# State products ahead of two q chunks on VectorE, and matmuls without a reader in three pauses of TensorE, in the even layer of a hybrid decoder step

## The chip, the core and the metric

The kernel runs on one core of a Trainium2 chip. The metric is the device time of one execution in microseconds (us). The time before is the median of three runs, 1298.27 us (1297.93 to 1298.41).

## What is computed

The reference is one inference step of a two-layer decoder for a prompt of 512 positions and a sample group of 8 x 4 positions, all float32, with D_MODEL 1024. Layer 0 is the even layer, and the change lies in it alone:

```
proj = h @ w_in                        # 1024 -> 512 q, 128 k, 128 v, 512 u
q = rope_partial(rmsnorm(q, g_q), pos) # 8 heads of 64
k = rope_partial(rmsnorm(k, g_k), pos) # 2 heads of 64
attn = banded_attention(q, k, v, sinks)       # window 128, learned sinks
x  = einsum(u, b);  s = scan(lambda, x)       # S5: complex diagonal state, 32 groups x 64
y  = einsum(s, c) + d_skip * u
g  = gelu(y);  ssm = g * sigmoid(g @ w_glu + b_glu)
out = concat(attn, ssm) @ w_out
```

Layer 1 is an mLSTM layer, and each layer ends in a SwiGLU FFN. The prompt's and the sample's outputs, the keys and values, and all final states are returned.

## The kernel before

Each engine has its own program, written out by hand in one function per engine (`pe`, `act`, `dve`, `pool`, `sp`), and they meet at semaphores that are named in `S[...]`. The order of work on an engine is the order of the text. Activations lie transposed, with 544 columns (512 of the prompt, 32 of the sample), and each weight panel of 1024 x 128 is split into a high and a low part, so that one product becomes three matmuls in a format that streams fast (`panel`, L785, two halves of 272 columns).

The even layer goes through ten input panels: four of u, then k, v and four of q. `NORMED = (4, 0, 1, 2, 3)` numbers k as n = 0 and the q chunks 0 to 3 as n = 1 to 4. For each n:

- `head_sums(n)` and `swapped(n)` on TensorE (L891 to L900) leave the heads' sums of squares in bank 4, and the chunk with its rotary halves exchanged in bank 7 (and a corner of bank 4);
- `rotated(n)` on VectorE (L1570, L1571) multiplies that by the sines into `B.sq`;
- `rope(n)` on VectorE (L1578, L1583) multiplies the chunk by the cosines and adds `B.sq`.

`norm` (L1564, L1566) turns the sums of squares of all q heads into inverse norms; ScalarE takes their root (L1299) and then loads the table for its exponentials (L1312).

The S5 part runs beside it. `increments(0..5)` on TensorE (L867) need the rows of u that a DMA brings back from a scratch tensor (`u_in`). VectorE turns them, scans them (L1643), and makes the states by two products and one sum for each of the real and imaginary part (L1647 to L1664): `h[0]` at L1654, `h[1]` at L1664, with one shared temporary `t`. `outputs(0)` on TensorE (L1016, L1022) waits for both.

Behind the panels stands a loop over eight attention units u (four row blocks for q chunks 0 and 1, then four for 2 and 3). On TensorE a unit is: `outputs(u)` for u < 4 (`cached_keys` for 4, `gated(u-5)` from 5 on, L1060), `transposes(u)` of the probabilities (L990), `output_columns(u)` (L1031), `scores(u+2)` (L973, L978), `values(u)` (L1000), and at u = 4 `states` (L1046, L1048). VectorE makes maxima and row scales (`maxima`, L1672 on), divides the probabilities (`normed`, L1713), and empties banks (`take_outputs`, L1740; `take_probs`, L1725; `take_columns`, L1746). ScalarE makes the exponentials (`exps`, L1312) and the other half of the copies (`take_outputs`, L1350). Transposes write banks 4 and 7, so `transposes(0)` can only run when `rotated(4)` and `norm` have read them.

Of the kernel before, what the change touches and what calls it, by code (L numbers as in the profile page):

```python
# [15 lines left out]
P = 128  # L16
D = 1024
DC = D // P
LP = 512
NB, NT = 8, 4  # L20
LS = NB * NT
T = LP + LS
# [560 lines left out]
def phase_even(K, block):  # L583
# [183 lines left out]
    def _(pe):  # L767
        def panel(p, k0=0, k1=DC, a=(K.xh, K.xl), before=None, order=range(DC)):
            s, i = p % 2, p // 2
            if k0 == 0:  # L770
                pe.wait_ge(K.lo_ready[s], g.n[s] + i + 1)
                if p in (1, 2):
                    pe.wait_ge(sem("resid_prompt"), DC)
                    pe.wait_ge(sem("resid_sample"), DC)
                elif p:
                    taken(pe, {3: 0, 4: 1, EVEN_OUT: EVEN_OUT - 1, EVEN_OUT + 1: EVEN_OUT - 2}.get(p, p - 2))
            b = acc_bank(p)
            for n in range(k0, k1):
                k = order[n]
                if before is not None:  # L780
                    before(k)
                for w, x, start, stop in ((K.whi, a[0], n == 0, False), (K.whi, a[1], False, False),
                                          (K.wlo, a[0], False, n == DC - 1)):
                    for h in range(2):
                        ins = pe.matmul(ps[:, b + h, 0:HT], w[s][:, k, :], x[:, k, h * HT:(h + 1) * HT],  # L785
                                        start=start, stop=stop)
            if k1 == DC:
                ins.then_inc(K.panel_done[s], 1)
# [67 lines left out]
        def increments(n):  # L856

            x, (j0, j1) = n // 3, PORTIONS[n % 3]
            if n == 0:
                pe.wait_ge(S["u_in"], 16 * SUB)  # L860
                pe.wait_ge(S["e"], 8)
            if n >= 2:
                pe.wait_ge(S["xsb"], 2 * (n - 1))
            for j in range(j0, j1):
                for two in range(2):
                    hp = slice(two * S5P, (two + 1) * S5P)
                    ins = pe.matmul(ps[hp, 5 + n % 2, (j - j0) * NS:(j - j0 + 1) * NS], E[x][:, j, hp], U[:, 2 * j + two, NB:NB + NS],  # L867
                                    start=True, stop=True)
            ins.then_inc(S["xpe"], 1)
# [90 lines left out]
            ins = pe.transpose(ps[:, 6, x * P:(x + 1) * P], B.h_nat[x][:], K.ident)  # L960
        ins.then_inc(S["h_t"], 1)
        panel(9, 3)

        def scores(u):
            i, hh = units[u]
# [76 lines left out]
        def states():  # L1042

            pe.wait_ge(S["kc"], 2)
            pe.wait_ge(S["fin"], 4)
            pe.transpose(ps[0:32, 5, 0:P], B.fin_p[:].rearrange("p x j -> p (x j)"), K.ident)  # L1046
            for x in range(2):
                ins = pe.transpose(ps[:, 6, x * P:(x + 1) * P], B.fin_s[x][:].rearrange("p b j -> p (b j)"), K.ident)  # L1048
            ins.then_inc(S["fin_t"], 1)
# [68 lines left out]
        pe.wait_ge(S["rs"], 4)  # L1118
        head_sums(4)
        swapped(4)  # L1120
        pe.wait_ge(S["rs"], 5)
        pe.wait_ge(S["ms"], 3)
        for u in range(8):
            if u < 4:
                outputs(u)
            elif u == 4:
                cached_keys()
            else:
                gated(u - 5)
            transposes(u)  # L1130
            if u < 4:
                output_columns(u)
            if u == 2:
                pe.wait_ge(S["rope"], 5)
            if u < 6:
                scores(u + 2)
            if u == 7:
                sample_scores(0)
            values(u)
            if u == 4:  # L1140
                states()
        gated(3)
        sample_scores(1)
        pe.wait_ge(S["ex"], 9)
# [256 lines left out]
    def _(dve):  # L1401
# [161 lines left out]
        def norm(src, rws, cs, k):  # L1563
            dve.tensor_scalar(B.inv[rws, cs], src, 1.0 / HD, EPS, ALU.mult, ALU.add).then_inc(S["ms"], 1)  # L1564
            dve.wait_ge(S["ms"], k)
            dve.reciprocal(B.inv[rws, cs], B.inv[rws, cs]).then_inc(S["rc"], 1)  # L1566

        def rotated(n):
            dve.wait_ge(S["swap"], n + 1)
            dve.tensor_tensor(B.sq[:, 0:LP], ps[:, 7, :], sin[:, 0:LP], ALU.mult)  # L1570
            dve.tensor_tensor(B.sq[:, LP:T], ps[:, 4, swapped_sample(n)], sin[:, LP:T], ALU.mult).then_inc(S["rs"], 1)  # L1571
        def rope(n):

            c = NORMED[n]
            dve.wait_ge(S["sq"], n + 1)
            if n:
                dve.wait_ge(S["cosg"], 2)
                dve.tensor_tensor(proj[:, c, :], proj[:, c, :], B.cos_q[:], ALU.mult).then_inc(S["qc"], 1)  # L1578
            else:
                dve.scalar_tensor_tensor(proj[:, c, :], proj[:, c, :], B.g_qk[:, 1:2], cos, ALU.mult, ALU.mult).then_inc(S["qc"], 1)  # L1580
            dve.wait_ge(S["qc"], n + 1)
            dve.wait_ge(S["rs"], n + 1)
            dve.tensor_tensor(proj[:, c, :], proj[:, c, :], B.sq[:], ALU.add).then_inc(S["rope"], 1)  # L1583
        rotated(0)
        rope(0)
        norm(ps[:, 4, 0:8], slice(0, P), slice(0, 8), 1)
# [59 lines left out]
        h = [H[x][:, :, NB + 1:NB + 1 + NSUB] for x in range(2)]  # L1646
        st(dve.tensor_tensor(R[0][:], X[0][:], rot[0][:], ALU.mult), sr)  # L1647
        rotated(3)
        rope(3)
        st(dve.tensor_tensor(t, X[1][:], rot[1][:], ALU.mult), sr)  # L1650
        st(dve.tensor_tensor(R[1][:], X[1][:], rot[0][:], ALU.mult), sr)
        st.sync()
        dve.wait_ge(S["ktp"], 1)
        dve.tensor_tensor(h[0], R[0][:], t, ALU.subtract).then_inc(S["h"], 1)  # L1654
        rotated(4)
        rope(4)
        dve.wait_ge(S["h"], 1)
        st(dve.tensor_tensor(t, X[0][:], rot[1][:], ALU.mult), sr)
        st(dve.memset(H[0][:, :, NB:NB + 1], 0.0), S["hz"])
        st(dve.memset(H[1][:, :, NB:NB + 1], 0.0), S["hz"])  # L1660
        dve.wait_ge(S["ssq"], 5)
        norm(ps[:, 4, 8:42], slice(0, P), slice(8, 42), 3)
        st.sync()
        dve.tensor_tensor(h[1], R[1][:], t, ALU.add).then_inc(S["h"], 1)  # L1664

        def maxima(u):
            if u < 8:
# [105 lines left out]
        maxima(0)  # L1773
        maxima(1)
        normed(0)
        for u in range(8):
            if u < 4:
                take_outputs(u)
            elif u == 4:
                dve.wait_ge(S["kct"], 1)  # L1780
                for x in range(2):
                    dve.tensor_copy(B.kc[:, 4 * x:4 * x + 4, :].rearrange("p b w -> p (b w)"), ps[:, 5 + x, :]).then_inc(S["kc"], 1)
            if u >= 5:
                glu_out(u - 5)
            take_probs(u)
            if u < 4:
                take_columns(u)
            if u < 6:
                maxima(u + 2)
            if u == 7:  # L1790
                maxima(8)
            low_out(u)
            if u == 4:
                dve.wait_ge(S["fin_t"], 1)
                dve.tensor_copy(B.t8[0:32].rearrange("p j b -> p (j b)"), ps[0:32, 5, 0:P]).then_inc(S["fin_sb"], 1)
                for x in range(2):
                    dve.tensor_copy(B.h_nat[x][:], ps[:, 6, x * P:(x + 1) * P]).then_inc(S["fin_sb"], 1)
            if u < 7:
                normed(u + 1)
            if u == 0:  # L1800
                finals()
            if u >= 5:
                low_s5(u - 5)
            if u in (4, 5):
                split_lo_of(dve, 6 + u)
# [1935 lines left out]
```

## Time and profile before

| what | value |
|---|---|
| median of three runs | 1298.27 us |
| the profiled execution, own time | 1296.65 us |
| its span | 1294.8 us |
| TensorE matmuls busy | 1252.6 us, 97% of the span, 9754 instructions |
| VectorE busy | 885.6 us, 68% |
| ScalarE busy | 583.3 us, 45% |
| GpSimd busy | 149.8 us, 12% |
| mean granted TensorE clock | 0.99 |

The span runs from the first to the last instruction of the profiled execution; its own time is 1.85 us longer. Busy shares are averages over the whole span, of which the even layer's attention and S5 part is only about a tenth (some 66 to 225 us from the start). A granted clock of 1.00 is 2.4 GHz and 0.50 is 1.2 GHz. In the rows below, a number in brackets with an arrow is the time an engine stood idle before an instruction, and what ended it.

### The profile page before, as it was taken

How to read it: one execution, taken by the hardware profiler on the slowest of the kernel's cores; microseconds unless marked ns; L12 is line 12 of the kernel's file. 1: busy time of each engine (PE TensorE's matmuls, PEld its weight loads, DVE VectorE, ACT ScalarE, POOL GpSimd, SP SyncE). 2: the span in 40 equal slices, each digit the busy share in tenths (PEclk: the TensorE clock that was granted, in tenths of full speed). 3: DMA queues.
4: the chain of work that ended last, by engine and by line, in shares of the span. 5: the costliest groups of instructions: out<-in, count | busy, mean ns of one | idle time of the engine just before them, and what ended most of it. 6: DMA issues, size and time to landing. Idle time of an engine off the chain costs nothing. (4 is left out here: it accounts for less than half of the span.)

```text
span 1294.8 us, 23950 instructions
## 1 busy us (share of the span) xinstructions
PE 1252.6 (97%) x9754; PEld 1203.5 (93%) x9754; DVE 885.6 (68%) x1362; ACT 583.3 (45%) x1050; POOL 149.8 (12%) x154
## 2 busy tenths in 40 slices
PE   7997989999999999999999999999999999999998
PEld 6986757999999999999999999999999999999998
DVE  5899674779847874786864444386798478747853
ACT  6432453245524653464434345642355246534542
POOL 3970000510000000002500000015100000000000
PEclk9999999999999999999999999999999999999999
DMA  7457010332232324232342122124523323242323
GB/s 186 118 72 148 18 56 1 99 115 81 81 116 77 104 74 122 82 99 68 86 131 66 52 68 64 56 66 115 147 71 91 112 77 104 76 126 82 98 69 100
DMA packets 235365, 115.69 MB, mean 89 GB/s; under 512 B 35124, under 2 KB 233224, under 8 KB 235224
## 3 DMA queue, kind: packets, MB, share of 16 engines
q1 hardware_dynamic: 232840, 113.46, 31.9%
q10 hardware_dynamic: 2416, 0.70, 0.4%
q8 instruction: 78, 1.28, 0.4%
q14 instruction: 31, 0.25, 0.1%
HBM read 107.77 MB, written 7.38 MB: 89 GB/s over the span
## 5 line engine op out<-in xcount | busy, mean ns | idle before, releaser
L2193 PE MATMUL ps<-ff_xh,ff_h 128*128 128x272 f32 x720 | 208.3, 289 | 3.6 <-ACT ff_a L2593 2.8
L2194 PE MATMUL ps<-ff_xl,ff_h 128*128 128x272 f32 x720 | 208.7, 290 | 0.0
L2195 PE MATMUL ps<-ff_xh,ff_l 128*128 128x272 f32 x720 | 207.7, 288 | 0.0
L2193 PEld LDWEIGHTS ps<-ff_xh,ff_h 128*128 128x128 f32 x720 | 135.7, 188 | 5.3 <-issue 3.9
L2195 PEld LDWEIGHTS ps<-ff_xh,ff_l 128*128 128x128 f32 x720 | 135.6, 188 | 0.0
L2194 PEld LDWEIGHTS ps<-ff_xl,ff_h 128*128 128x128 f32 x720 | 135.2, 188 | 0.0
L2090 DVE TENSOR_TENSOR wlo<-wraw,whi 128x1024 fp32r<-128x1024 f32 (+1 forms) x60 | 74.0, 1233 | 26.6 <-ACT whi L2085 26.2
L3006 PE MATMUL ps<-xh,whi 128*128 128x272 f32 x400 | 87.1, 299 | 0.0
L2085 ACT CAST whi<-wraw 128x1024 fp32r<-128x1024 f32 (+1 forms) x60 | 59.9, 998 | 60.0 <-PE ps L2195 59.4
L2193 PE MATMUL ps<-ff_xh,ff_tails 128*128 128x272 f32 x288 | 83.2, 289 | 0.0
L2194 PE MATMUL ps<-ff_xl,ff_tails 128*128 128x272 f32 x288 | 83.1, 289 | 0.0
L2195 PE MATMUL ps<-ff_xh,ff_tails 128*128 128x272 f32 x288 | 82.8, 288 | 0.0
L3006 PE MATMUL ps<-xh,wlo 128*128 128x272 f32 x400 | 82.6, 288 | 0.0
L3006 PE MATMUL ps<-xl,whi 128*128 128x272 f32 x400 | 82.5, 288 | 0.0
L2509 DVE TENSOR_TENSOR ff_low<-ff_low,resid 128x544 f32<-128x544 f32 x32 | 23.2, 726 | 84.0 <-ACT ff_low L2720 84.0
L2193 PE MATMUL ps<-xh,whi 128*128 128x272 f32 x256 | 74.5, 291 | 0.0
L2195 PE MATMUL ps<-xh,wlo 128*128 128x272 f32 x256 | 74.1, 289 | 0.0
L2194 PE MATMUL ps<-xl,whi 128*128 128x272 f32 x256 | 73.8, 288 | 0.0
L2719 ACT COPY ff_low<-ps 128x184 f32<-128x184 f32 x32 | 10.0, 313 | 125.1 <-PE ps L2234 125.1
L3006 PEld LDWEIGHTS ps<-xh,whi 128*128 128x128 f32 x400 | 62.8, 189 | 2.2 <-issue 0.7
L2231 PE MATMUL ps<-hx_a,whi 128*128 128x364 f32 x256 | 63.2, 327 | 0.0
L2231 PE MATMUL ps<-hx_b,whi 128*128 128x364 f32 x256 | 63.2, 327 | 0.0
(629 smaller groups left out, 3524.8 us busy)
## 6 DMA issues: line engine op xcount, KB each, us to landing
ff_raw<-in_w_up SPq DMA_DIRECT2D x72, 256.0 KB, 3.3
ff_raw<-in_w_gate SPq DMA_DIRECT2D x72, 256.0 KB, 4.2
wraw<-in_w_down SPq DMA_DIRECT2D x64, 256.0 KB, 3.0
wraw<-in_w_in_odd SPq DMA_DIRECT2D x48, 256.0 KB, 3.0
wraw<-in_w_down SPq DMA_DIRECT2D x32, 192.0 KB, 2.6
wraw<-in_w_in_even SPq DMA_DIRECT2D x20, 256.0 KB, 4.6
wraw<-in_w_gate SPq DMA_DIRECT2D x16, 256.0 KB, 3.1
wraw<-in_w_up SPq DMA_DIRECT2D x16, 256.0 KB, 3.1
```

What stands on the lines that cost most here:

```text
L2085: act.copy(K.whi[s][:, 0:kc(q), :], K.wraw[s][:, 0:kc(q), :]).then_inc(K.hi_ready[s], 1)
L2090: dve.tensor_tensor(K.wlo[s][:, 0:kc(q), :], K.wraw[s][:, 0:kc(q), :], K.whi[s][:, 0:kc(q), :].bitcast(F32), ALU.subtract).then_inc(K.lo_r ...
L2193: pe.matmul(out, hi, xh, start=first, stop=False, skip_group_check=onto)
L2194: pe.matmul(out, hi, xl, start=False, stop=False, skip_group_check=onto)
L2195: return pe.matmul(out, lo, xh, start=False, stop=last, skip_group_check=onto)
L2231: pe.matmul(ps[:, 2 * s + h, 0:WIDE], K.whi[s][:, k, :], x[:, h * WIDE:(h + 1) * WIDE], start=first, stop=False)
L2509: dve.tensor_tensor(low[s][:], low[s][:], x, ALU.add).then_inc(low_added[s], 1)
L2719: act.copy(low[s][:, 0:2 * LOW].rearrange("p (a t) -> p a t", a=2), ps[:, 2 * s:2 * s + 2, HT:WIDE]).then_inc(low_taken[s], 1)
L3006: ins = pe.matmul(ps[:, 2 * s + h, 0:HT], w[s][:, k, :], a[:, k, h * HT:(h + 1) * HT], start=start, stop=stop)
```

## The change

On VectorE, `rope(3)` and `rope(4)` move behind the first three steps of the attention loop's work: `rope(3)` behind `normed(0)`, `rope(4)` behind `take_columns(0)`. `rotated(4)` and `norm` move behind `h[1]`. As `rope(3)` now runs after `rotated(4)`, the latter writes a buffer of its own (`K.sq`). On TensorE, matmuls into a bank that nobody reads stand in three places: 10 ahead of `increments(0)`, 13 ahead of `outputs(0)`, 10 behind `states`. The wait for `rotated(4)` and `norm` moves from ahead of `outputs(0)` to behind it.

```diff
             if n == 0:
+                pe.wait_ge(S["e"], 8)
+                for _ in range(10):
+                    pe.matmul(ps[:, 5, :], K.whi[0][:, 0, :], K.xh[:, 0, 0:LP], start=True, stop=True)
                 pe.wait_ge(S["u_in"], 16 * SUB)
-                pe.wait_ge(S["e"], 8)
...
+        def keep_clock(bank, n):
+
+            for _ in range(n):
+                pe.matmul(ps[:, bank, :].rearrange("p (c k) -> p c k", c=2), B.identr[:],
+                          B.band[:].unsqueeze(1).broadcast_to([P, 2, 2 * P]), start=True, stop=True)
...
         swapped(4)
-        pe.wait_ge(S["rs"], 5)
-        pe.wait_ge(S["ms"], 3)
+        pe.wait_ge(S["h0"], 2)
+        pe.wait_ge(S["ktc"], 1)
+        keep_clock(5, 13)
         for u in range(8):
             if u < 4:
                 outputs(u)
+                if u == 0:
+                    pe.wait_ge(S["rs"], 5)
+                    pe.wait_ge(S["ms"], 3)
...
             if u == 4:
                 states()
+                keep_clock(7, 10)
...
+        turned = (B.sq, K.sq)
+
         def rotated(n):
             dve.wait_ge(S["swap"], n + 1)
-            dve.tensor_tensor(B.sq[:, 0:LP], ps[:, 7, :], sin[:, 0:LP], ALU.mult)
-            dve.tensor_tensor(B.sq[:, LP:T], ps[:, 4, swapped_sample(n)], sin[:, LP:T], ALU.mult).then_inc(S["rs"], 1)
+            t = turned[n == 4]
+            dve.tensor_tensor(t[:, 0:LP], ps[:, 7, :], sin[:, 0:LP], ALU.mult)
+            dve.tensor_tensor(t[:, LP:T], ps[:, 4, swapped_sample(n)], sin[:, LP:T], ALU.mult).then_inc(S["rs"], 1)
...
         rotated(3)
-        rope(3)
         st(dve.tensor_tensor(t, X[1][:], rot[1][:], ALU.mult), sr)
         st(dve.tensor_tensor(R[1][:], X[1][:], rot[0][:], ALU.mult), sr)
         st.sync()
         dve.wait_ge(S["ktp"], 1)
         dve.tensor_tensor(h[0], R[0][:], t, ALU.subtract).then_inc(S["h"], 1)
-        rotated(4)
-        rope(4)
         dve.wait_ge(S["h"], 1)
         st(dve.tensor_tensor(t, X[0][:], rot[1][:], ALU.mult), sr)
...
+        st.sync()
+        dve.tensor_tensor(h[1], R[1][:], t, ALU.add).then_inc(S["h"], 1)
+        rotated(4)
         dve.wait_ge(S["ssq"], 5)
         norm(ps[:, 4, 8:42], slice(0, P), slice(8, 42), 3)
-        st.sync()
-        dve.tensor_tensor(h[1], R[1][:], t, ALU.add).then_inc(S["h"], 1)
...
         normed(0)
+        rope(3)
         for u in range(8):
...
             if u < 4:
                 take_columns(u)
+            if u == 0:
+                rope(4)
```

On VectorE, from `h[0]` on, the program stood like this before (`s_h_r`, `s_h_i` are `h[0]`, `h[1]`; `s_tp` is the temporary `t`; `at_sq` is `B.sq`; `ev_proj` the projected chunks):

```order
L1654 TENSOR_TENSOR s_h_r<-s_r_r,s_tp 128x16x64
L1570 TENSOR_TENSOR at_sq<-ps,cst 128x512
L1571 TENSOR_TENSOR at_sq<-ps,cst 128x32
L1578 TENSOR_TENSOR ev_proj<-ev_proj,at_cos_q 128x544
L1583 TENSOR_TENSOR ev_proj<-ev_proj,at_sq 128x544
L1658 TENSOR_TENSOR s_tp<-s_x_r,s_rot_i 128x1024
L1659 MEMSET s_h_r 128x16
L1660 MEMSET s_h_i 128x16
L1564 TENSOR_SCALAR at_inv<-ps 128x34
L1566 RECIPROCAL at_inv<-at_inv 128x34
L1664 TENSOR_TENSOR s_h_i<-s_r_i,s_tp 128x16x64
```

and stands like this now:

```order
L1670 TENSOR_TENSOR s_h_r<-s_r_r,s_tp 128x16x64
L1672 TENSOR_TENSOR s_tp<-s_x_r,s_rot_i 128x1024
L1673 MEMSET s_h_r 128x16
L1674 MEMSET s_h_i 128x16
L1676 TENSOR_TENSOR s_h_i<-s_r_i,s_tp 128x16x64
L1586 TENSOR_TENSOR sq<-ps,cst 128x512
L1587 TENSOR_TENSOR sq<-ps,cst 128x32
L1577 TENSOR_SCALAR at_inv<-ps 128x34
L1579 RECIPROCAL at_inv<-at_inv 128x34
```

The chain to `h[1]` has lost the four instructions of `rotated(4)` and `rope(4)` and the two of `norm`; two instructions of `rope(3)`, ahead of this piece, are gone from it too. `rotated(4)` and `norm` stand behind `h[1]`.

Also on VectorE, at the head of the attention loop, the program now reads as follows, from the division of unit 0's probabilities (`at_p_148`) to the first maximum of unit 2 (`s_y` and `s_up` are the S5 outputs before and after their transposition, `at_pt` the transposed probabilities):

```order
L1728 TENSOR_TENSOR at_p_148<-at_p_148,at_den 128x4x128
L1595 TENSOR_TENSOR ev_proj<-ev_proj,at_cos_q 128x544
L1600 TENSOR_TENSOR ev_proj<-ev_proj,at_sq 128x544
L1755 COPY s_y_134<-ps 72x4x8x16
L1740 COPY at_pt_152<-ps 128x256
L1761 COPY s_up_130<-ps 128x512
L1762 COPY s_up_130<-ps 128x32
L1595 TENSOR_TENSOR ev_proj<-ev_proj,at_cos_q 128x544
L1600 TENSOR_TENSOR ev_proj<-ev_proj,sq 128x544
L1687 TENSOR_REDUCE at_mx<-ps 128x2 x2
```

The two pairs on `ev_proj` are new here; without them the rows are those of before.

## Rows read from the trace of the kernel before

**Rows 1.** Windows of TensorE: us, length, busy (instructions), granted clock, DMA share, GB/s
```profile
75.30:78.70 3.40, 3.40 (x35) 0.50 0.14 31
123.10:129.90 6.80, 3.31 (x16) 0.50 0.72 269
143.60:146.90 3.30, 3.30 (x14) 0.50 0.00 0
170.90:174.20 3.30, 3.17 (x7) 0.50 0.18 48
205.10:208.40 3.30, 3.30 (x17) 0.50 0.00 0
208.50:1293.00 1084.50, 1074.54 (x8378) 1.00 0.31 89
49.00:53.00 4.00, 4.00 (x34) 1.00 0.73 197
```

**Rows 2.** Timeline of TensorE: start us, us, line, operands, count, [idle before <-releaser]
```profile
75.01 1.72 PE L867 MATMUL ps<-s_u,s_e_r 128*64 128x72 f32 x28 [2.63 <-DMA s_u<-u_scratch]
...
126.59 3.56 PE L1016 MATMUL ps<-s_g,s_u 128*72 128x128 f32 x16 [6.96 <-DVE s_h_i L1664]
...
131.98 0.65 PE L990 MATMUL ps<-cst,at_p 128*128 128x128 f32 x4
133.15 0.72 PE L1031 MATMUL ps<-cst,s_y 72*128 72x72 f32 x8 [0.52 <-ACT s_y L1350]
...
142.69 0.69 PE L1031 MATMUL ps<-cst,s_y 72*128 72x72 f32 x8 [1.84 <-DVE s_y L1740]
...
147.48 1.97 PE L1016 MATMUL ps<-s_g,s_u 128*72 128x128 f32 x16
...
171.03 5.51 PE L1060 MATMUL ps<-s_up,s_wg 128*128 128x272 f32 x16 [2.67 <-DVE s_h_nat_i L1797]
...
179.89 3.93 PE L1060 MATMUL ps<-s_up,s_wg 128*128 128x272 f32 x16
```

**Rows 3.** Timeline of VectorE, from the S5 factors to the maxima of unit 2
```profile
90.58 2.06 DVE L1600 TENSOR_TENSOR s_f_r<-s_f_r,s_f_tmp 128x1152 f32<-128x1152 f32 x1
...
121.35 0.68 DVE L1570 TENSOR_TENSOR at_sq<-ps,cst 128x512 f32<-128x512 f32 x1
...
122.05 0.71 DVE L1578 TENSOR_TENSOR ev_proj<-ev_proj,at_cos_q 128x544 f32<-128x544 f32 x1
...
123.44 1.22 DVE L1658 TENSOR_TENSOR s_tp<-s_x_r,s_rot_i 128x1024 f32<-128x1024 f32 x1
...
124.62 0.17 DVE L1564 TENSOR_SCALAR at_inv<-ps 128x34 f32<-128x34 f32 x1
...
125.11 1.16 DVE L1664 TENSOR_TENSOR s_h_i<-s_r_i,s_tp 128x1024 f32<-128x1024 f32 x1
...
129.82 0.69 DVE L1713 TENSOR_TENSOR at_p<-at_p,at_den 128x512 f32<-128x512 f32 x1
...
135.50 1.29 DVE L1672 TENSOR_REDUCE at_mx<-ps 128x2 f32<-128x512 f32 x2 [0.80 <-PE ps L978]
```

**Rows 4.** Timeline of ScalarE, from the root of the norms to unit 0's first exponential
```profile
125.22 0.23 ACT L1299 ACTIVATE at_inv<-at_inv 128x34 f32<-128x34 f32 x1 [9.98 <-DVE at_inv L1566]
125.47 1.28 ACT L1312 ACT_TABLE_LOAD   x1
127.42 0.46 ACT L1312 ACTIVATE at_p<-ps,at_nm,at_inv 128x128 f32<-128x128 f32 x1 [0.67 <-DVE at_nm L1695]
```

**Rows 5.** Timeline of TensorE at `scores(1)`: the two matmuls of the form that `keep_clock` issues
```profile
115.52 0.48 PE L973 MATMUL ps<-at_band,at_identr 128*128 128x512 f32 x1
...
115.84 0.40 PE L973 MATMUL ps<-at_band,at_identr 128*128 128x512 f32 x1
```

**Rows 6.** The DMAs that fill `G` (`s_g`): starts of the eight issues; the last one's size, us to landing
```profile
L671 SPq DMA_DIRECT2D s_g<-kernel_scratch x8: 303/639/1694, 109.4 to 114.8; - x8
...
s_g<-kernel_scratch SPq DMA_DIRECT2D x1, 32.0 KB, 6.9
```

More of the change, by code:

```diff
@@ L1582, in rope @@
             dve.wait_ge(S["rs"], n + 1)
-            dve.tensor_tensor(proj[:, c, :], proj[:, c, :], B.sq[:], ALU.add).then_inc(S["rope"], 1)
+            dve.tensor_tensor(proj[:, c, :], proj[:, c, :], turned[n == 4][:], ALU.add).then_inc(S["rope"], 1)
         rotated(0)
```

## The prediction

> **What bounds the kernel now.** Start with the windows of TensorE and their granted clock [rows 1]. From 208.5 us to the end it is busy 1074.54 of 1084.50 us, all of it at 2.4 GHz. Nothing in that stretch is touched, so it simply starts earlier or later: what the even layer gains by 208 us, the run gains. Ahead of it the first five windows are stretches at 1.2 GHz. Each has something in front of it that the timeline shows [rows 2]: pauses of 2.63 us (ending at 75.01), 6.96 (126.59), 1.84 (142.69) and 2.67 (171.03). The fifth, from 205.1, has no such pause in my rows. So a pause costs twice: the idle time, and half the speed for a while behind it. What the lower clock does to one group is plain: the same 16 matmuls of `outputs` take 3.56 us at 126.59 and 1.97 at 147.48, a factor of 1.81, and the 16 of `gated` 5.51 us at 171.03 and 3.93 at 179.89.
>
> Next, the timeline of VectorE, because `h[1]` ends the longest pause [rows 3], and that of ScalarE, because the first exponential decides what comes after it [rows 4].
>
> **The ten matmuls ahead of `increments(0)`.** Price of one matmul: 34 panel matmuls of 272 columns fill 4.00 us [rows 1], 0.118 each, so 0.22 us for 512 columns as an estimate. The pair of the very form starts 0.32 apart, but the first of a group is longer (0.48 against 0.40) [rows 5]. I take 0.22 and keep 0.32 as the upper end. Ten are 2.2 us (3.2 at most) in a pause of 2.63 that a DMA ends [rows 2]; they hide. They should keep the clock up from 75.3 to 78.7, where TensorE worked 3.40 us at half speed [rows 1]: up to 1.7 us. I count it as 0. VectorE sets the pace here, not TensorE: the last S5 factor, for which `kernel_rows` on TensorE waits, ends at 90.58 + 2.06 = 92.64 [rows 3] and is made without any work of TensorE from behind the pause. An earlier TensorE meets that wait instead. Bounds: 1.7 gained, and 0.6 lost if a matmul costs 0.32.
>
> **The chain to `h[1]`.** Out of it go: `rope(4)`, 122.05 to 123.44, 1.39; `rope(3)`, the same two instructions on the same shape, 1.39; `rotated(4)`, 121.35 to 122.05, 0.70; `norm`, 124.62 to 125.11, 0.49 [rows 3]. Sum 3.97. Two waits lose their cover: the temporary is rewritten right behind `h[0]`, and `h[1]` follows its operands directly. I estimate 0.1 each: instructions that don't wait begin before the one ahead has ended (123.44 + 1.22 against 124.62), and these no longer can. So `h[1]` starts 3.77 earlier, at 121.34, and ends at 122.50. `outputs(0)` began 0.32 behind its end [rows 2, 3], so now at 122.8. Two other things could hold it. `G` has landed by 114.8 + 6.9 = 121.7 [rows 6], 0.8 sooner. The 13 matmuls begin where the pause began, at 126.59 - 6.96 = 119.6, and take 2.9 us, to 122.5; at 0.32 each they would end at 123.8, a us late.
>
> **What that is worth further on.** `outputs(0)` took 5.39 us to 131.98 [rows 2]; at the higher clock 5.39 - 1.59 = 3.80, so it ends near 126.6, over 5 us earlier. But the next step needs unit 0's probabilities, and there the moved `norm` bites. `rotated(4)` and the first part of `norm` now stand behind `h[1]`: 122.50 less the 0.08 by which its successor overlaps it, + 0.70 = 123.2. ScalarE's root followed `norm` by 0.60 (124.62 to 125.22), so 123.8; then the root 0.25 and the table load 1.28 [rows 4], to 125.35. Before, that load was hidden: the first exponential waited 0.67 for VectorE and started at 127.42. Now the load ends last, and the exponential gains 127.42 - 125.35 = 2.07, not 3.77. From there the chain is as long as it was: the probabilities end at 130.51 - 2.07 = 128.4, and ScalarE's copy that ended the wait before `output_columns(0)` [rows 2] lets it start at 133.15 - 2.07 = 131.08. `rope(3)` sits on VectorE between the two, 1.39 us from 128.4, and the copy behind it (0.7) ends at 130.5: hidden by 0.5.
>
> So TensorE now pauses from 126.6 to 128.4, works 0.5 us, and pauses again to 131.1. Pauses of 1.84 and 2.63 us cost the clock [rows 1, 2], so I expect a new stretch at 1.2 GHz from about 130. From `output_columns(0)` to the maxima of unit 2 took 135.50 - 133.15 = 2.35; times 1.81 is 4.25, so 131.08 + 4.25 = 135.3: 0.2 us gained. `rope(4)` is hidden there: VectorE waited 0.80 for TensorE at that place [rows 3] and now waits longer than the 1.39. Of 2.07 us, 0.2 is left.
>
> **The stretch from 143.6.** With unit 1's transposes ending later against the copy that follows, the pause before `output_columns(1)` (1.84 before) shrinks to about 1.3, since `outputs(1)` is partly done at the lower clock. I take it that this is too short to cost the clock, as nearest to no row here but below all four pauses that did. Then the stretch from 143.6 to 146.9 runs at full speed: 3.30 us at half is up to 1.65, say 1.6. It counts in full, since VectorE's maxima waited for the scores in this loop [rows 3].
>
> **The ten matmuls behind `states`.** They start where the pause began, 171.03 - 2.67 = 168.4, and end at 170.6 (171.6 at 0.32 each, 0.5 late). `gated(0)` still starts when VectorE has copied the states, and takes 3.93 instead of 5.51: 1.58, say 1.6. GpSimd's copy of q, which waits for `rope(4)`, is used only by the sample scores at the loop's end.
>
> **Sum.** 0 + 0.2 + 1.6 + 1.6 = 3.4 us. The profiled execution took 1296.65, so 1293.2 against it; its time is 1.6 below the median, and against the median of 1298.27 the forecast is **1294.9 us**. A measurement can tell 0.2%, 2.6 us, from no change: the line is at 1295.7.
>
> **Rivals.**
> 1. *The clock holds through the new pauses.* The Trainium skill, "TensorE: Matmul & The Clock Gate", section "Why this matters for your kernels", asks for no idle gaps above about 3 us between bursts of matmuls; by that neither new pause would cost anything. The trace disagrees on the same size: 2.63, 2.67 and even 1.84 us were followed by 0.50. What the mechanism would give, from rows: `output_columns(0)` keeps its 2.07, `rope(4)` is then in the way by 1.39 - 0.80 = 0.59, leaving 1.5; with 1.6 and 1.6 that is 4.7, 1293.6 us. If the shift also dissolves the stretch from 205.1 (3.30 at half, 1.6), 1292.0. Chance of either part 0.25.
> 2. *The stretch from 143.6 stays,* because the pause before `output_columns(1)` is still long enough. Gain 0.2 + 1.6 = 1.8: 1296.5. Chance 0.24. For it: pauses vary with each neighbour's tenth of a us.
> 3. *The reader-less matmuls don't hold the clock,* the change not doing what it says. Then the stretches at 143.6 and 170.9 both stay, gain 0.2: 1298.1. Against it: they are the same operation and width as the score matmuls, which run at full clock. Chance 0.06.
> 4. *Slower: the last ten run at half clock.* If one more low stretch begins shortly before `states` ends, each costs double, 4.4 us, and they end at 172.8, 1.8 behind where `gated(0)` could start; its 1.6 gain is eaten. The low stretch itself costs 1.6. With the stretch from 143.6 kept, the balance is 0.2 - 1.8 + 1.6 - 1.6: 1.6 slower, 1299.9; at 0.32 each, so 0.64 at half clock, they end at 174.8 and it is 3.6 slower, 1301.9. It decides on the clock at the end of `states`, where only a pause ahead of `transposes(4)` could have lowered it. Chance 0.05.
>
> **How the numbers follow.** The forecast has 0.40, rivals 1 to 4 0.25, 0.24, 0.06 and 0.05. Faster by over 0.2%: rival 1, and the forecast except where it falls short by 0.8 us, 0.62 in all. Slower by over 0.2% is the upper half of rival 4 with something unforeseen, 0.04; the rest, 0.34, is within 0.2%. The range runs from 1291.8 (rival 1 with all its parts) to 1297.4 (rival 2 with the half us or so by which matmuls at 0.32 come late); beyond it lie rivals 3, 4 and the unbounded 1.7 of the first pause.
>
> **What would show it.** `h[1]` ending about 122.5 and `outputs(0)` 16 matmuls in 2.0 us; the first exponential right behind the table load; two pauses of about 2 us around `transposes(0)`, then a granted clock of 0.50 from about 130; 1.00 from 144 to 147 and from 171 to 174; no pause of TensorE where `increments(0)` begins, but one ahead of `kernel_rows`. Wrong would be: `outputs(0)` waiting on `G` or on the 13 matmuls, a low stretch at 144 or 171, or a TensorE that carries 1.5 us from the first pause past 93 us.

## The result and the profile after

The changed kernel took 1292.68 us, the median of 7 runs (1289.72 to 1294.14); the kernel before, run beside it, 1296.59 (7 runs, 1294.55 to 1298.41). The ratio is 0.9957 with a 95% interval of 0.9942 to 0.9972. In a second comparison the changed kernel had 0.9965 [0.9953, 0.9977]. By these ratios it gains 5.6 us (3.6 to 7.5) and 4.5 us (3.0 to 6.1); the forecast was 3.4, just below the first interval and inside the second. The two medians alone lie 3.9 us apart, so the size of the gain is known to a us or two. The profiled execution took 1292.33 us, with a span of 1290.5.

Windows of TensorE in the changed kernel (us, length, busy and instructions, granted clock, DMA share, GB/s), in the order of [rows 1]:
```profile
75.30:78.70 3.40, 3.16 (x52) 1.00 0.40 90
123.10:129.90 6.80, 4.62 (x54) 1.00 0.85 307
131.00:137.80 6.80, 5.83 (x25) 0.50 0.03 7
143.60:146.90 3.30, 3.30 (x29) 1.00 0.00 0
170.90:174.20 3.30, 3.30 (x17) 1.00 0.15 45
201.90:205.20 3.30, 3.30 (x27) 1.00 0.00 0
208.50:1288.00 1079.50, 1070.54 (x8345) 1.00 0.31 89
```
Of the five stretches at half clock none stands in its place any more. The one at 131.0 is the new one that the prediction expected behind the pauses around `transposes(0)`. The window at 201.9 holds the work that stood at 205.1 before: that stretch is gone too, and this the sum had not counted. The trace before has a sixth one, which [rows 1] leaves out:
```profile
44.60:48.00 3.40, 3.40 (x17) 0.50 0.87 264
```
It is missing in this profile of the changed kernel and back in the second one (44.4), although the change touches nothing ahead of 70 us.

The timeline of TensorE, against [rows 2]:
```profile
71.90 2.45 PE L862 MATMUL ps<-xh,whi 128*128 128x512 f32 x10
75.54 1.10 PE L869 MATMUL ps<-s_u,s_e_r 128*64 128x72 f32 x28 [1.20 <-DMA s_u<-u_scratch]
...
120.23 3.23 PE L969 MATMUL ps<-at_band,at_identr 128*128 128x512 f32 x13
123.56 1.94 PE L1024 MATMUL ps<-s_g,s_u 128*72 128x128 f32 x16
...
129.48 0.63 PE L998 MATMUL ps<-cst,at_p 128*128 128x128 f32 x4 [2.08 <-DVE at_p L1728]
131.97 1.22 PE L1039 MATMUL ps<-cst,s_y 72*128 72x72 f32 x8 [1.86 <-ACT s_y L1363]
...
143.40 0.69 PE L1039 MATMUL ps<-cst,s_y 72*128 72x72 f32 x8 [1.05 <-DVE s_y L1755]
...
146.62 1.97 PE L1024 MATMUL ps<-s_g,s_u 128*72 128x128 f32 x16
...
167.24 2.54 PE L969 MATMUL ps<-at_band,at_identr 128*128 128x512 f32 x10
170.16 3.90 PE L1068 MATMUL ps<-s_up,s_wg 128*128 128x272 f32 x16 [0.38 <-DVE s_h_nat_i L1815]
...
198.76 0.50 PE L1084 MATMUL ps<-at_sband,at_identr 128*128 128x512 f32 x1 [0.81 <-ACT s_sg L1372]
...
202.27 0.52 PE L785 MATMUL ps<-ev_yh,whi 128*128 128x272 f32 x2
...
214.09 1.93 PE L1109 MATMUL ps<-at_pts,at_vc 128*64 128x128 f32 x16
```
The 16 matmuls of `outputs(0)` take 1.94 us instead of 3.56. Two new pauses, 2.08 and 1.86 us, stand around `transposes(0)`, and behind them `output_columns(0)` takes 1.22 us instead of 0.72: the half clock again. The pause ahead of `output_columns(1)` has shrunk to 1.05 and costs no clock. The row at 198.76 has the pause that the prediction did not see: 0.81 us ahead of the second half's sample scores. The last two rows begin the attention's output panel and the second sample values. The trace before, at the same work and at two places ahead of it:
```profile
165.15 0.66 PE L990 MATMUL ps<-cst,at_p 128*128 128x128 f32 x4 [1.29 <-DVE at_p L1713]
...
186.40 1.08 PE L1000 MATMUL ps<-at_pt,at_v_a 128*64 128x256 f32 x8 [1.70 <-DVE at_pt L1725]
...
201.22 0.49 PE L1076 MATMUL ps<-at_sband,at_identr 128*128 128x512 f32 x1 [0.81 <-ACT s_sg L1359]
...
204.73 0.61 PE L785 MATMUL ps<-ev_yh,whi 128*128 128x272 f32 x2
...
218.10 1.93 PE L1101 MATMUL ps<-at_pts,at_vc 128*64 128x128 f32 x16
```
The pause of 0.81 us is there too, 3.8 us ahead of the fifth stretch. Longer ones, of 1.29 and 1.70 us, have no low stretch behind them.

ScalarE, against [rows 4], and VectorE, against [rows 3]:
```profile
124.69 0.23 ACT L1312 ACTIVATE at_inv<-at_inv 128x34 f32<-128x34 f32 x1 [8.69 <-DVE at_inv L1579]
124.94 1.28 ACT L1325 ACT_TABLE_LOAD   x1
126.24 0.46 ACT L1325 ACTIVATE at_p<-ps,at_nm,at_inv 128x128 f32<-128x128 f32 x1
```
```profile
122.23 1.23 DVE L1676 TENSOR_TENSOR s_h_i<-s_r_i,s_tp 128x1024 f32<-128x1024 f32 x1
...
128.65 0.69 DVE L1728 TENSOR_TENSOR at_p<-at_p,at_den 128x512 f32<-128x512 f32 x1
...
136.19 1.29 DVE L1687 TENSOR_REDUCE at_mx<-ps 128x2 f32<-128x512 f32 x2 [0.79 <-PE ps L986]
```
The first exponential now follows the table load without a gap: the load is no longer covered. `h[1]` starts 2.88 us earlier than in [rows 3], the maxima of unit 2 0.69 later. This execution is 0.8 us late as a whole there; the second profile (`changed_again`) is not. Starts in us, the forecast's worked out from its gains (from `outputs(2)` on 1.8 off, from `transposes(5)` on 3.4):

| start of | before | forecast | first profile | second profile |
|---|---|---|---|---|
| `kernel_rows` | 92.94 | 92.9 | 93.52 | 92.69 |
| `h[1]` | 125.11 | 121.34 | 122.23 | 121.42 |
| `outputs(0)` | 126.59 | 122.8 | 123.56 | 122.75 |
| first exponential | 127.42 | 125.35 | 126.24 | 125.42 |
| `output_columns(0)` | 133.15 | 131.08 | 131.97 | 131.15 |
| maxima of unit 2 | 135.50 | 135.3 | 136.19 | 135.37 |
| `outputs(2)` | 147.48 | 145.7 | 146.62 | 145.78 |
| `transposes(5)` | 176.38 | 173.0 | 173.90 | 173.07 |
| attention's output panel | 204.73 | 201.3 | 202.27 | 201.43 |
| second sample values | 218.10 | 214.7 | 214.09 | 213.22 |
| end of span | 1294.8 | 1291.4 | 1290.5 | 1291.6 |

The second profile follows the forecast within 0.2 us to the output panel, and between it and the second values leaves it by 1.5. There it is 4.9 us ahead of the kernel before; at the end of the span 3.2 of them are left. The loss shows at a place that nobody touched. Windows of that second execution:
```profile
129.70:136.50 6.80, 5.35 (x23) 3.12 (x24) 4.41 (x9) 1.74 (x4) 0.29 (x1) 0.50 0.04 12
826.00:832.80 6.80, 6.80 (x28) 5.62 (x28) 1.99 (x5) 2.09 (x5) 0.00 (x0) 0.50 0.01 2
```
The columns are busy time of TensorE, its weight loads, VectorE, ScalarE and GpSimd, then the clock, DMA share and GB/s. At 826 us, in the mLSTM layer, TensorE is busy all the time and still falls to half clock; the way from there to the layer's output panel (823.13 to 851.53) takes 28.40 us, in the first profile 25.42 (825.01 to 850.43). This stretch is in some profiles and not in others, of kernels built on either of the two.

### The profile page after: what moved, and what is told of

Its sections match the earlier page's. It is cut to its first block and busy times, and to the rows that moved or that the text cites. A ratio compares the mean times of both kernels' runs of the same rounds, so it can differ in the third digit from the quotient of the medians.

```text
span 1290.5 us, 24016 instructions
## 1 busy us (share of the span) xinstructions
PE 1256.0 (97%) x9787; PEld 1204.6 (93%) x9787; DVE 885.4 (69%) x1362; ACT 583.7 (45%) x1050; POOL 152.8 (12%) x154
## 3 DMA queue, kind: packets, MB, share of 16 engines
q8 instruction: 78, 1.28, 0.4%
```

## Experiments

Each run stands beside the kernel before on the same chip. Low time is the part of the span at half clock, worked out as 2 x (1 - mean clock) x span of each timed execution, and its mean over the executions; the kernel before has 26.5 us over 122 executions. "Low stretches" are those of the profiled execution, start and length, without the one at the very end.

| run | ratio, 95% | median us (n) | low time | low stretches, us |
|---|---|---|---|---|
| `before_again` | 0.9996 [0.9981, 1.0010] | 1296.40 (12) | 25.5 | 75.5, 123.2 (6.8), 143.7, 171.0, 205.2 |
| `changed_again` | 0.9965 [0.9953, 0.9977] | 1293.44 (12) | 16.6 | 44.4, 129.7 (6.8), 826.0 (6.8) |
| `dve_only` | 0.9978 [0.9962, 0.9994] | 1296.06 (12) | 23.7 | 77.4, 121.7 (6.8), 142.2 (6.8), 172.9, 831.7 (6.8) |
| `pe_only` | 0.9964 [0.9949, 0.9980] | 1292.39 (12) | 12.5 | 43.8, 125.7, 142.8 |
| `no_first_ten` | 0.9967 [0.9950, 0.9984] | 1293.55 (12) | 17.2 | 44.8, 75.5, 130.2 (6.8) |
| `no_thirteen` | 0.9968 [0.9948, 0.9988] | 1291.78 (12) | 17.2 | 120.1 (6.8), 140.6 |
| `no_last_ten` | 0.9988 [0.9973, 1.0004] | 1296.86 (12) | 20.3 | 43.2, 132.0, 169.5 |
| `fill_pauses` | 0.9969 [0.9950, 0.9987] | 1294.49 (12) | 10.3 | 824.2 (10.2) |
| `fill_and_norm` | 0.9964 [0.9946, 0.9982] | 1293.26 (12) | 13.8 | 141.0, 199.1 (6.8), 676.9 |
| `ten_only` | 0.9992 [0.9975, 1.0009] | 1296.08 (12) | 23.5 | 76.2, 124.0 (6.8), 144.5, 202.5 (6.8), 680.4, 834.0 (6.8) |
| `two_pauses_and_ten` | 0.9973 [0.9959, 0.9987] | 1295.72 (12) | 20.9 | 44.3, 75.0, 122.8, 143.2, 201.3 (6.8), 679.1 |
| `hold_before_scores` | 0.9985 [0.9971, 1.0000] | 1297.21 (12) | 25.3 | 77.9, 125.7 (6.8), 146.2, 173.5, 832.3 (6.8) |
| `ten_and_hold` | 0.9973 [0.9958, 0.9989] | 1294.78 (12) | 22.2 | 77.5, 121.9 (10.2), 145.8 |
| `fill_and_hold` | 0.9942 [0.9923, 0.9961] | 1290.39 (6) | 7.3 | 44.9 |

Lengths without a number are 3.4. The single execution `no_last_ten_again` (1292.06 us) had 130.8 and 168.4. The first profile of the kernel before had 44.6, 75.3, 123.1 (6.8), 143.6, 170.9 and 205.0, that of the changed kernel 131.0 (6.8).

**The kernel before once more** shows how far its own times spread.

> The kernel before, once more. If the places where the TensorE clock falls are fixed by the program, its profile shows the five stretches at 0.50 at the same places as the first profile (75, 123, 144, 171, 205 us). If they vary from one execution to the next, as the spread of its times suggests (1294.55 to 1298.41 us), some of them are missing or moved, and stretches of about 3.3 us at 0.50 account for differences of up to 1.65 us each. Ratio 1.000 in any case.

It is the same kernel: 1294.38 to 1300.96. Eight of its executions lie at 1294.4 to 1296.8 with a mean clock of 0.990 to 0.993, four at 1299.2 to 1301.0 with 0.986 to 0.989. Its profile has the five stretches of [rows 1] in their places, the one at 44.6 not.

**VectorE's order alone**, without the 33 matmuls:
```diff
-                for _ in range(10):
-                    pe.matmul(ps[:, 5, :], K.whi[0][:, 0, :], K.xh[:, 0, 0:LP], start=True, stop=True)
...
-        keep_clock(5, 13)
...
-                keep_clock(7, 10)
```


> The new order on VectorE and the moved wait, without any of the 33 matmuls. Theory (a sum of separate parts): h[1] ends some 3.6 us earlier, outputs(0) starts near 123 us but runs at half clock (16 matmuls in 3.5 us) and ends just before unit 0's probabilities; the first exponential is 2.0 us earlier and output_columns(0) too; the stretch at 171 us stays. Gain 0.2 to 2.0 us, 1.2 as the middle. Rival (the matmuls make the whole gain): no gain, within 0.3 us of the kernel before. Second rival (VectorE's order makes the whole gain): 4 to 5 us.

The ratio is 0.9978, a gain of 2.9 us (0.8 to 4.9) where 2.0 at most was expected. In its profile the stretch at 171 us is there (172.9), the one at 143 is twice as long (142.2, with a pause of 2.29 us ahead of `output_columns(1)`), and the one at 205 is missing. From `kernel_rows` to the second values, a way that doesn't depend on how late an execution is as a whole, it takes 123.63 us (94.22 to 217.85); the two profiles of the kernel before have 125.16 and 125.20. The 1.5 us between them are about what the stretch at 205 costs, so this trace shows no gain that is the order's own.

**The matmuls alone**, VectorE's order as before (the wait for `rotated(4)` and `norm` stays behind `outputs(0)`, as in the change).

> The 33 matmuls without a reader and the moved wait, with VectorE's order as before. Theory: h[1] as late as before, the 13 fill only 3 of 7 us ahead of outputs(0) and 3.5 us of pause remain; the ten behind states remove the stretch at 171 us, 1.6 us; the first ten remove the one at 75 us without an effect on the end. Gain 1.6 us. Rival (VectorE's order makes the whole gain): 0. Rival (the ten ahead of increments count too): 3 us.

0.9964, a gain of 4.7 us where 1.6 was expected, and as much as the whole change in the repeat. There is no low stretch at 75, 171 or 205. The one at 143 is there (142.8), behind a pause of 1.85 us ahead of `output_columns(1)`, as in [rows 2]. From `kernel_rows` to the second values it takes 122.18 us (92.39 to 214.57), in the two profiles of the changed kernel 120.57 and 120.53. So by the traces the matmuls alone have 3.0 of the 4.6 us, and the other 1.6 are the stretch at 143. The new order alone does not take that one away (`dve_only`); the changed kernel, with both, lacks it. The times can't tell `pe_only` from the whole change.

**Each group of matmuls taken out of the changed kernel**, one at a time: first the ten ahead of `increments(0)`, then the thirteen ahead of `outputs(0)`, then the ten behind `states` (each one block of the diff above).

> The changed kernel without the ten matmuls ahead of increments(0). Theory: TensorE is 1.5 us late behind the pause wherever the clock falls there, and kernel_rows still starts when VectorE has made its last factor, so the time is that of the changed kernel within 0.3 us (ratio to the kernel before near 0.996 to 0.997). Rival (the first ten carry part of the unexpected gain): 1 to 1.6 us slower than the changed kernel.

> The changed kernel without the 13 matmuls ahead of outputs(0). Theory: outputs(0) runs its 16 first matmuls in 3.5 us at half clock, but unit 0's probabilities (some 5.6 us behind h[1]) end last anyway, so output_columns(0) starts as in the changed kernel and the time is the same within 0.5 us. Rival (the 13 are what the order on VectorE needs to pay): 1.5 to 2 us slower than the changed kernel.

> The changed kernel without the ten matmuls behind states. Theory (the stretch at 171 us brings the one at 205 us with it): both come back, so it is 3.2 us slower than the changed kernel and close to the 2 us gain of the VectorE order at best (ratio to before 0.998 to 0.9995). Rival (the stretch at 205 us is a matter of chance, apart from the ten): 1.6 us slower than the changed kernel, ratio 0.997, and no stretch at 203 us in the profile.

Without the first ten the stretch at 75.5 is back and the gain stays: 0.9967, with `kernel_rows` at 93.44 (93.52 and 92.69 with them) and 120.27 us from there to the second values (213.71), as with them. What runs there at half clock isn't on the path. Without the thirteen, `outputs(0)` runs at half clock, as a window and the timeline of `no_thirteen` show:
```profile
120.10:126.90 6.80, 4.90 (x28) 0.50 1.01 327
```
```profile
122.00 3.66 PE L1024 MATMUL ps<-s_g,s_u 128*72 128x128 f32 x16 [3.38 <-DVE s_h_i L1675]
...
128.11 0.66 PE L998 MATMUL ps<-cst,at_p 128*128 128x128 f32 x4
```
and that only uses up the pause ahead of `transposes(0)`, which now follow without one. In return the stretch at 131 is missing and the one at 143 is back (140.6), behind a pause of 2.28 us: one stands in for the other, and from `kernel_rows` to the second values it takes 120.74 us (91.73 to 212.47), as in the changed kernel. The ratio is 0.9968; no loss by leaving out the thirteen can be seen. Without the last ten 0.9988 is left, a gain of 1.6 us. The stretch at 171 us is there in both profiles of this kernel (169.5 and 168.4), and from `gated(0)` to `transposes(5)` it takes 5.43 us (168.73 to 174.16) where the changed kernel takes 3.74 (170.16 to 173.90). But the one at 205 us, which by the theory was to come back with it, is missing there, too. The profiled execution was the shortest of the 12, so one more was looked at:

> A second look at the changed kernel without the ten matmuls behind states: its first profile (1291.6 us, clock 0.996) was one of the two fastest of 12 executions, the other ten had a clock of 0.990 to 0.992 and 1295.6 to 1298.0. Theory: an ordinary execution of it (1296 to 1297) has low stretches at both 170 and 204 us. Rival: it has only the one at 170 us, and the rest of the low time lies elsewhere (at 75 to 145 or at 825 us).

It took 1292.06 us, again less than nearly all of the 12, and had nothing at 205, so the question stayed open.

**The new pauses filled.** Seven matmuls behind `outputs(0)` and seven behind `transposes(0)`:
```diff
+                    keep_clock(7, 7)
             elif u == 4:
...
             transposes(u)
+            if u == 0:
+                keep_clock(2, 7)
```


> The changed kernel with seven matmuls without a reader in each of the two new pauses, ahead of transposes(0) and of output_columns(0). Theory: the stretch at 0.50 from 131 us is gone, output_columns(0) as before that, outputs(1) 1.9 us earlier, then rope(4) on VectorE ends last and takes 0.6 of it: 1.3 us faster than the changed kernel by the maxima of unit 2, ratio to before near 0.995. Rival (unit 2's work waits for VectorE anyway): within 0.3 us of the changed kernel.

In the profile the stretch at 131 us is gone, and the first one at all stands at 824.2; from `outputs(0)` to `outputs(2)` it takes 21.67 us (123.72 to 145.39) instead of 23.06. That is 1.4, close to what the first rival priced for a clock that holds here (1.5 in place of 0.2). The ratio, 0.9969, hides it: five executions took 1289.1 to 1290.0 us at a clock of 0.998 and 0.999, seven 1294.2 to 1297.6 at 0.993 to 0.996. The profile is one of the seven. Windows of TensorE:
```profile
120.00:150.00 30.00, 27.13 (x241) 1.00 0.35 96
800.00:824.20 24.20, 24.06 (x200) 1.00 0.18 50
824.20:834.40 10.20, 10.20 (x43) 0.50 0.16 45
```
The pause ahead of `output_columns(1)` has grown to 2.29 us, and here no low stretch follows it. Most of what was saved in the even layer is lost in the mLSTM layer, behind 24 us in which TensorE stood still for 0.14: of 5.3 us by the second values (212.84 against 218.10) 2.0 are left at the end of the span (1292.8 against 1294.8).

**Also the norm ahead of `h[1]`**, so that the table load is covered again:
```diff
+        dve.wait_ge(S["swap"], 5)
+        norm(ps[:, 4, 8:42], slice(0, P), slice(8, 42), 3)
         # h[1]
...
-        dve.wait_ge(S["ssq"], 5)
-        norm(ps[:, 4, 8:42], slice(0, P), slice(8, 42), 3)
```


> As the one with the filled pauses, and norm stands ahead of h[1] again (rotated(4) stays behind it). Theory (the uncovered table load limits the gain): the root and the load of ScalarE come 1.8 us earlier, the first exponential then waits for the maxima and starts 0.4 to 0.5 us earlier relative to the end of VectorE's scans; 0.4 us faster than with the filled pauses alone. Rival: norm's 0.5 us on the chain to h[1] costs as much as it gains: the same time.

0.9964. From `outputs(0)` to `output_columns(0)` it takes 7.56 us (122.32 to 129.88) where `fill_pauses` took 8.41, 0.85 less. Its profile shows low stretches at 141.0 and, of double length, at 199.1, and the run can't separate 0.85 us from that.

**The last ten alone, in the kernel before.** By then I held that these ten take away the stretch at 171 us and, with it, the one at 205.

> The kernel before with one thing added: ten matmuls without a reader behind states (the last of the three groups); VectorE's order and the other two pauses as before. Theory (the ten remove the low stretch at 171 us and, with it, the one at 205 us): no low stretch in the profile between 165 and 215 us, the other stretches of before (75, 123, 143) still there, values of sample 2 start at most 67.6 us after outputs(2) where the kernel before has 70.6, ratio 0.9977 (0.996 to 0.999), which is 3 us. Rival (as forecast: the ten are worth the 171 us stretch alone, the one at 205 us stays): 69 us, ratio 0.9988. Rival (the ten need the groups ahead of them or the new order): no change, ratio 1.000.

The theory fell. The ratio is 0.9992, where 0.9977 was expected. In the profile the 171 us stretch is gone, and the next one is twice as long, not gone. Windows of `ten_only`, columns as for `changed_again`:
```profile
165.00:175.00 10.00, 8.93 (x46) 6.50 (x47) 7.93 (x18) 9.06 (x23) 0.00 (x0) 1.00 0.06 16
196.00:202.40 6.40, 5.59 (x20) 3.43 (x19) 4.22 (x13) 4.85 (x12) 0.00 (x0) 1.00 0.00 0
202.50:209.30 6.80, 6.80 (x26) 5.37 (x25) 0.93 (x2) 0.00 (x0) 0.00 (x0) 0.50 0.00 0
834.00:840.80 6.80, 6.80 (x28) 5.68 (x27) 3.28 (x6) 3.39 (x6) 0.00 (x0) 0.50 0.01 2
```
Two runs beside it belong to this: the changed kernel again, and a smaller version (new order, seven and seven in the new pauses, ten behind `states`, without the first ten and the thirteen).

> The changed kernel once more, on the same chip as the kernels beside it, for a second profile. Theory: again no low stretch at 171 and none at 205 us; a stretch near 131 us as in its first profile; ratio 0.9957 to 0.997. Rival (the stretch at 205 us was missing in the first profile by chance): it is there again and the ratio is 0.998.

> The changed kernel without the first ten matmuls and without the thirteen ahead of outputs(0), with the seven in each of the two new pauses and with the ten behind states. Theory (the first ten and the thirteen are worth nothing on the path, whatever the clock does there; filling the new pauses takes the stretch at 131 us away): ratio 0.9964, executions at 1289.5 where no stretch falls at 825 us. Rival (the thirteen hold the clock for the second turn's h[1] and products, and without them that is lost): 1 us more, ratio 0.9972.

The changed kernel has no stretch at 171 or 205 in its second profile either. The smaller version has the double one at 201.3, and with 0.9973 it is no better; 0.9964 was expected, 0.9972 by its rival, and the interval holds both. Its part of the theory, that the stretch near 131 goes, held (122.8 and 143.2 are the two left there).

**The 205 us stretch by itself.** Four matmuls into a free bank, in the 0.81 us pause:
```diff
         gated(3)
+        keep_clock(3, 4)
         sample_scores(1)
```
alone in the kernel before, then there with the ten behind `states`, then on top of `fill_pauses`.

> The kernel before with four matmuls without a reader between gated(3) and the second half's sample scores (in the 0.81 us pause that ends at 201.2 us), and nothing else. Theory (the stretch at 205 us is set off by that pause and the 64-row score products behind it, and can be held off there): none in the profile between 196 and 212 us, the one at 171 us still there; from the attention output panel to the second values 11.8 us where before has 13.37; 1.5 us of gain, ratio 0.9989. Rival (the fall comes from the 64-row products, not the pause): the stretch stays, ratio 1.0000 to 1.0003. Mean clock up by 0.0026 in the first case.

> The kernel before with the ten matmuls behind states and the four ahead of the second half's sample scores. Theory (the two stretches at 171 and 205 us are worth 1.6 and 1.5 us, and each goes by its own matmuls; the ten alone only pushed the second one on): neither in the profile, ratio 0.9976, mean time 3 us under the kernel before. Rival (a stretch that is held off here comes back further on, as at 680 and 834 us in the run with the ten alone): low time and ratio as with the ten alone, 0.999.

> The changed kernel with the seven matmuls in each of its two new pauses and the four ahead of the second half's sample scores. Theory (the even layer then stays at full clock from 44 us to its end): no low stretch between 75 and 250 us in the profile, ratio 0.9960; executions of 1289.5 where none falls at 680 or 830 us, 1294 to 1296 where one does. Rival (the four add to the path what the clock gives): 0.9970, nothing under 1290.

With the four alone the profile has no low stretch at 205 and still has the one at 171; windows (columns as for `changed_again`) and timeline of `hold_before_scores`:
```profile
173.50:176.90 3.40, 3.40 (x9) 2.53 (x8) 2.25 (x2) 2.24 (x9) 0.00 (x0) 0.50 0.16 43
203.00:216.00 13.00, 12.06 (x75) 9.11 (x74) 6.33 (x16) 4.45 (x12) 0.00 (x0) 1.00 0.00 0
```
```profile
202.32 1.28 PE L967 MATMUL ps<-at_band,at_identr 128*128 128x512 f32 x4
203.49 0.49 PE L1082 MATMUL ps<-at_sband,at_identr 128*128 128x512 f32 x1
```
From the output panel to the second values it takes 11.82 us (207.00 to 218.82), before 13.37. The ratio, 0.9985, has its interval end at 1.0000, so the 1.5 us are shown by the trace more than by the time. Nor does one profile show that the four did it: of the 14 profiles without them nine have no stretch there either; the three with them have none. The mean clock barely rose (low time 25.3 us), against what I expected; the profile has a stretch of 6.8 us at 832.3, which those of the kernel before have not. The ten and the four together give 0.9973, where 0.9976 was expected, with neither stretch in the profile.

On top of `fill_pauses` the four give 0.9942 [0.9923, 0.9961], where 0.9960 was expected, the best version of this study, though from six executions, and its interval overlaps that of the changed kernel. Its windows:
```profile
48.30:80.00 31.70, 30.85 (x274) 29.11 (x274) 24.83 (x36) 10.69 (x19) 30.25 (x32) 1.00 0.80 124
80.00:120.00 40.00, 38.77 (x381) 33.95 (x381) 38.19 (x38) 13.74 (x31) 11.51 (x5) 1.00 0.44 67
120.00:150.00 30.00, 27.15 (x248) 21.27 (x246) 24.88 (x64) 14.99 (x47) 0.30 (x1) 1.00 0.32 93
150.00:175.00 25.00, 23.31 (x182) 17.22 (x182) 18.27 (x45) 15.21 (x41) 0.55 (x1) 1.00 0.23 70
175.00:215.00 40.00, 36.71 (x210) 27.39 (x206) 22.49 (x53) 16.84 (x44) 0.00 (x0) 1.00 0.05 14
215.00:1287.00 1072.00, 1063.37 (x8292) 1044.11 (x8292) 725.86 (x1051) 482.63 (x819) 80.58 (x53) 1.00 0.31 90
```
From 48.3 us to 1287.0 of 1287.6 nothing runs at half clock.

## Why the prediction was right in sign and too small

- **First ten: 0.** They took 2.45 us (forecast 2.2) and left a pause of 1.20 where none was expected (the second profile has none); the stretch at 75.3 went, and it was worth nothing, as `no_first_ten` shows. This step held.
- **The chain to `h[1]` and the table load.** The second profile has 3.69 us for `h[1]` (3.77) and 2.00 for the exponential (2.07). The load ends last, as forecast.
- **0.2 of it left at the maxima of unit 2.** Measured 0.13, with the new stretch at 129.7. Rival 1's premise, that the clock holds through the new pauses, is out: 2.08 and 1.86 us of idle time stand ahead of a new stretch in all five profiles that have them. The Trainium skill, "TensorE: Matmul & The Clock Gate", section "Why this matters for your kernels", warns of gaps above about 3 us. Here the measurement decides: pauses of 1.8 to 2.7 us were mostly, though not always, followed by half clock. `fill_pauses` shows what that rival priced, 1.4 us.
- **The stretch at 143.6: 1.6.** Gone in both profiles, with pauses of 1.05 and 1.28 (forecast 1.3); from `output_columns(1)` to `outputs(2)` it takes 3.22 us, before 4.79. By `outputs(2)` the second profile has 1.70 of the 1.8. The prediction had no row for so short a pause; the trace before has two, 1.29 and 1.70 us, both without a stretch behind them. Length alone does not decide, though, so there is luck in this step: ahead of `output_columns(1)` none of the four pauses of 1.05 to 1.52 us in the 17 profiles had a low stretch behind it, ten of the 13 of 1.83 to 2.30 us had one, and three had not (1.85 in `no_last_ten_again`, 2.29 in `fill_pauses` and `fill_and_hold`). And the step is tied to the one before it: in the six profiles with the new order and without the stretch at 131 the pause is 2.3 us long.
- **The stretch at 171: 1.6.** Gone in each of the 11 profiles of kernels with the ten matmuls, there in all six of kernels without them. 5.35 us became 3.74.
- **What failed: the sum left the stretch at 205.1 in.** "The fifth, from 205.1, has no such pause in my rows", it said, and so let it go only inside rival 1, tied to pauses 75 us earlier. The trace had a pause there that I did not read, 0.81 us, 3.8 us ahead of it. The stretch is missing in both profiles of the changed kernel, though rival 1's premise did not hold. Output panel to second values: 13.37 before, 11.82 and 11.79 after, 1.55 us or a little more. `hold_before_scores` has the same 11.82. With it the sum is 3.4 + 1.5 = 4.9, inside both intervals, and it is what the second profile is ahead by at the second values (218.10 against 213.22). That this term also makes up the difference in the median times is not shown: the intervals of the two ratios are wider than 1.5 us.
- **Also not so: "what the even layer gains by 208 us, the run gains".** In the second profile 4.9 us at the second values are 3.2 at the end of the span, with a stretch at half clock at 826 us that the trace before does not have. The prediction gave this part of the run no term and no spread.
- **The reference.** The forecast's number stood on three runs within 0.5 us of 1298.27. Over more runs the kernel before goes from 1293.3 to 1304.1, so those three say little on where its middle is. Against the 1296.59 of seven runs the same 3.4 us would have given 1293.2, close to the 1292.68 measured. The ends of the forecast's range, 1291.8 and 1297.4, lie 0.2 and 0.4 us outside what the sums named for them give (1292.0 and 1297.0); nothing hangs on that.

What stays open: why the changed kernel is free of the 205 us stretch without the four matmuls, when `ten_only`, `two_pauses_and_ten` and `fill_and_norm` have it at double length. It is also missing in `dve_only` and `no_last_ten`, so it doesn't hang on the ten. The pause of 0.8 us is in all profiles, except where the four matmuls fill it, so it alone does not decide. Where the stretch comes, it starts 3.6 to 3.8 us behind the start of the sample scores in the two profiles of the kernel before, and 2.2 to 2.3 us behind it in the three with the double one, with the same work ahead of it. So its start is not tied to that work alone, and it may be the moment at which an execution reaches the place that decides. In that case its absence from the changed kernel is a matter of chance; two profiles can't rule it out. Nor is it settled whether a stretch avoided in the even layer makes one at 680 or 830 us likelier.

## What to carry to other kernels

Read TensorE's granted clock over the whole span first, list every stretch at half speed, and ask for each whether TensorE sets the pace there: of those here, three cost 1.5 to 1.6 us each, the one at 75 us nothing. Then look at what TensorE did ahead of each one, and do not take a stretch without a long pause in front for fixed: count it as likely to change whenever the work ahead of it moves. Never conclude from one profile that an edit took a stretch away; look for the same stretch in profiles without the edit. Ask of the mean clock of many executions, not of one profile, what a kernel's usual low time is.

## What the runs showed of the hardware that was not expected

- The same pause is followed by half clock in one execution and not in another. At 43 us, ahead of everything that any version changes, 13 of the 17 profiles have a pause of 1.99 to 2.45 us; seven of them have a low stretch behind it and six have not. The four with 1.43 to 1.77 us have none. With the same 1.99 us, the kernel before has the stretch (44.6) and `no_thirteen` has not, in this order:
```profile
43.28 0.49 PE L785 MATMUL ps<-xh,whi 128*128 128x272 f32 x2 [1.99 <-DVE s_ub L1499]
```
```profile
43.29 0.49 PE L785 MATMUL ps<-xh,whi 128*128 128x272 f32 x2 [1.99 <-DVE s_ub L1511]
```
  Against this, the ten matmuls behind `states` are clear: 11 profiles with them and six without show no exception.
- The clock also falls where TensorE hardly pauses: in the mLSTM layer at 824 to 834 us, in 5 of the 17 profiles of this study (three have one at 677 to 680 us). In `dve_only` the work at the fall is products of 32 rows between panels:
```profile
830.57 1.07 PE L3256 MATMUL ps<-ml_at_s,ml_v_s 32*128 32x32 f32 x8
831.57 0.72 PE L3020 MATMUL ps<-xh,whi 128*128 128x272 f32 x2
...
833.12 1.22 PE L3259 MATMUL ps<-ml_at_s,ones 32*128 32x256 f32 x2
```
  A stretch of 6.8 us costs 3.0 us there (28.40 against 25.42), one of 10.2 us 4.5 (29.92).
- The Trainium skill, "TensorE: Matmul & The Clock Gate", section "HAM oscillation — how this bites in real kernels", prices time at half clock at half of itself. Where TensorE sets the pace the trace nearly agrees (1.55 to 1.6 us for 3.4). Over all 291 executions, within each kernel, a microsecond more of low time goes with 0.35 us more of run time. That some stretches lie off the path, as the one at 75 us, is one reason; that the mean clocks are recorded in steps of 0.001, 2.6 us of low time, may be another.
